# Finished rows inside the expert tiles: the tile of a row's higher expert gathers the residual, adds, normalises and stores

## The chip, the cores and the metric

One core of a Trainium2 chip runs the whole program. Times are device microseconds of one execution. TensorE does matrix products and transposes, VectorE and ScalarE work on 128 partitions, GpSimd issues the indirect DMAs (rows picked by a column of indices), and SyncE issues the plain ones. All matrix products are in fp32r on operands split into a high and a low part, three products for one.

## The reference

One layer of a decoder for 2048 prompt tokens and 8 x 8 sample tokens with 1024 features: a mixer (not touched by this change), a residual, then a hierarchical mixture of experts and a last normalisation. What matters here:

```python
# router: best of 4 groups (softmax p1), then the best 2 of its 4 experts
flat = g_idx * EXPERTS_PER_GROUP + e_idx            # two different experts of 16 per token
gates = sum(one_hot(flat) * softmax(v2) * p_top)
a = t @ w_gate[e];  b = t @ w_up[e]                  # 1024 -> 256 each
hid = silu(a) * b * gate
out = hid @ w_down[e]                                # 256 -> 1024
x = x + g2 * (sum over the token's two experts)      # x: the residual after the mixer
y = x * rsqrt(mean(x * x) + EPS) * final_norm_g      # last normalisation
```

`g2` is one row for all prompt tokens and one per sample sequence. `y_prompt` and `y_sample` are the outputs in question.

## The kernel before, in words

The stages follow one another: `front` and `middle` (the mixer, up to about 714 us), `routing`, `experts`, `final_norm`. `middle` leaves `h2_d` (the experts' input rows) and `acc_d` in HBM: `acc_d` holds the residual rows of the prompt, zeros for the sample rows, and 128 spare rows behind them.

`routing` sorts the 2 x 2112 (token, expert) pairs by expert into tiles of 128 slots; each expert begins a new tile. VectorE does this in a chain of small steps, each waiting for the one before (`ch.link`). A matrix product with one-hot columns turns it into `R.idx` (slot to token), `R.gate` and `R.to` (slot to row of `acc_d`; an empty slot writes into a spare row). In this input there are 43 tiles of 16 experts, two or three each. `R.tab` holds each tile's expert and a code: bit 0 set in the first tile of an expert, bit 1 when the next tile begins one.

`experts` is a software pipeline over tiles, two per turn of a loop with a bound from the data. In TensorE's order, iteration s is: `gate_up(s)` with the transposes of tile s-1's hidden values in its middle, `turn(s+1)` (transposes of the gathered rows), `down(s-1)`. VectorE: `hidden_lo(s-1)`, `hidden(s)`, `x_lo_of(s+1)`, `out(s-1)` (L2351: the down product times the row of `g2`, into `osb`), then by the code the low parts of the next weights (L2322, three quarters of gate/up after the last tile of an expert, one quarter and L2328, the down weights, after the first). ScalarE does the high parts and SiLU in the same order. Each engine is in order, so a wait stops all that is behind it.

GpSimd, iteration g: `gather(g)` (a copy of the index column L1893, then the indirect DMA L1896) once `turn(g-2)` is done, then `scatter(g-4)`: a copy of the column (L2221), a wait for `out(g-4)`, a wait for the landing of the scatter before, and the indirect DMA L2228, which adds 128 rows of 4 KB into `acc_d`:

```python
pool.wait_ge(oev, OEV0 + t + 1)
pool.wait_ge(added, 16 * t)
```

The wait keeps two scatters from adding to one row at the same time. SyncE loads expert e+2's gate, up (1 MB each) and down weights (1 MB) when the buffers of expert e are split; both are double-buffered.

`final_norm` begins when all engines have ended `experts`. SyncE loads the 16 prompt tiles and the sample rows from `acc_d`; per tile ScalarE takes the sum of squares (L2491) and the root (L2494), VectorE the mean, the reciprocal and the product (L2508 to L2512), and SyncE stores `y`. For samples `acc_d` holds only the experts' sum, so these rows are first multiplied by their `g2` and added to `x2s_d`.

## Time and profile before

| | us |
|---|---|
| median of three runs (lowest, highest) | 1266.79 (1263.98, 1268.75) |
| profiled execution, its own time | 1266.45 |
| its span, first to last instruction | 1264.7 |
| stretch of the expert tiles, first to last scatter | 796.5 to 1201.2 |
| first load of the last stage to the end | 1211.5 to 1264.7 |

The profile is one execution. A page sums up busy time by engine and line; other views give the instructions in order of time, who waited for whom, and the chain of work that ended last. "idle before <- X" names what released an engine. A scatter or gather on GpSimd has two times: the time the engine needs to issue it (its row), and the later landing of its data, which shows only where somebody waits for it. TensorE's clock has two levels, 1.2 and 2.4 GHz; the granted clock is a share of the upper.

### The profile page before, as it was taken

The numbers are of one execution on the slowest core, as the hardware profiler recorded it, in microseconds if no ns is written. First come the engines' busy times: TensorE is split into PE (matmuls) and PEld (weight loads), VectorE is DVE, ScalarE is ACT, GpSimd is POOL, SyncE is SP. The second block draws the span as 40 slices with busy tenths as digits, with TensorE's granted clock in tenths as the row PEclk, the third lists the DMA queues.
The fourth block names the chain that finished last, engine by engine and source line by source line (L and its number), as shares of the span: only waits on it lengthen the run. The fifth ranks groups of instructions, "written<-read, shape, count | busy, mean of one in ns | idle before, by whom it ended". The sixth has DMA issues, their size and how long they took to land. (4 is left out here: it accounts for less than half of the span.)

```text
span 1264.7 us, 18067 instructions
## 1 busy us (share of the span) xinstructions
PE 1050.4 (83%) x5424; PEld 798.6 (63%) x5425; DVE 759.8 (60%) x1238; ACT 513.6 (41%) x764; POOL 261.1 (21%) x316
## 2 busy tenths in 40 slices
PE   4599999997488979999998335999999999999800
PEld 2266767675256758777877234877887778778600
DVE  2746566650389954378887694555666555564335
ACT  2522333311152325345664303554565445543224
POOL 0025343442130000000000001333333323232200
PEclk9799999998788989998999666999999999999955
DMA  9814646483684449476666527697899878755479
GB/s 294 323 37 118 195 128 185 130 267 116 182 139 128 157 142 274 148 210 221 212 218 233 179 73 248 157 276 215 219 288 267 222 221 224 215 104 105 76 223 374
DMA packets 175748, 244.74 MB, mean 194 GB/s; under 512 B 70775, under 2 KB 130887, under 8 KB 174615
## 3 DMA queue, kind: packets, MB, share of 16 engines
q1 hardware_dynamic: 150921, 180.32, 45.0%
q0 software_dynamic: 12528, 45.62, 15.9%
q10 hardware_dynamic: 12246, 18.14, 4.1%
q8 instruction: 29, 0.48, 0.2%
q14 instruction: 24, 0.20, 0.0%
HBM read 167.79 MB, written 75.84 MB: 193 GB/s over the span
## 5 line engine op out<-in xcount | busy, mean ns | idle before, releaser
L120 PE MATMUL experts_psGU<-weights_we_hi,experts_x_hi 128*128 (+1 forms) x344 | 145.1, 422 | 8.6 <-DVE experts_x_lo L2332 6.1
L122 PE MATMUL experts_psGU<-weights_we_lo,experts_x_hi 128*128 (+1 forms) x344 | 137.6, 400 | 0.0
L121 PE MATMUL experts_psGU<-weights_we_hi,experts_x_lo 128*128 (+1 forms) x344 | 137.5, 400 | 0.0
L2228 POOL DMA_INDIRECT acc_d<-experts_o_sb,experts_to_col x43 | 75.5, 1756 | 154.8 <-DMA acc_d<-experts_o_sb,experts_to_col 71.9
L120 PE MATMUL front_psM<-front_hT_hi,front_w_hi 128*128 128x512 f32 x256 | 105.1, 411 | 0.0
L121 PE MATMUL front_psM<-front_hT_hi,front_w_lo 128*128 128x512 f32 x256 | 100.0, 391 | 0.0
L122 PE MATMUL front_psM<-front_hT_lo,front_w_hi 128*128 128x512 f32 x256 | 99.9, 390 | 0.0
L120 PEld LDWEIGHTS experts_psGU<-weights_we_hi,experts_x_hi 128*128 128x128 f32 x344 | 65.7, 191 | 34.5 <-issue 22.6
L2332 DVE TENSOR_TENSOR experts_x_lo<-experts_psX,experts_x_hi 128x1024 fp32r<-128x1024 f32 x44 | 53.9, 1225 | 44.7 <-ACT experts_x_hi L2264 44.7
L122 PEld LDWEIGHTS experts_psGU<-weights_we_lo,experts_x_hi 128*128 128x128 f32 x344 | 65.6, 191 | 15.7
L121 PEld LDWEIGHTS experts_psGU<-weights_we_hi,experts_x_lo 128*128 128x128 f32 x344 | 66.0, 192 | 12.2
L120 PE MATMUL experts_psD<-weights_wd_hi,experts_hT_hi 128*128 x172 | 72.1, 419 | 1.8 <-DVE experts_hT_lo L2344 1.8
L2338 DVE SCALAR_TENSOR_TENSOR experts_hid<-experts_sg_e,all_gate,experts_psGU 128x256 f32<-128x256 f32 x43 | 20.7, 480 | 84.6 <-ACT experts_sg_e L2270 84.6
L2322 DVE TENSOR_TENSOR weights_we_lo<-weights_we_raw,weights_we_hi (+1 forms) x60 | 70.7, 1219 | 0.0
L2351 DVE TENSOR_TENSOR experts_o_sb<-experts_psD,experts_g2r 128x1024 f32<-128x1024 f32 x43 | 52.7, 1225 | 27.0 <-PE experts_psD L122 27.0
L2264 ACT CAST experts_x_hi<-experts_psX 128x1024 fp32r<-128x1024 f32 x44 | 44.7, 1016 | 59.6 <-DMA experts_g<-mod_d 38.6
L122 PE MATMUL experts_psD<-weights_wd_lo,experts_hT_hi 128*128 x172 | 68.6, 399 | 0.0
L121 PE MATMUL experts_psD<-weights_wd_hi,experts_hT_lo 128*128 x172 | 68.6, 399 | 0.0
L1979 POOL IOTA routing_io_i<- 128x128 int32 x1 | 0.2, 235 | 330.7 <-POOLq L111 330.7
L120 PE MATMUL middle_psO<-middle_ws_hi,middle_m_hi 128*128 128x512 f32 (+1 forms) x136 | 56.6, 416 | 4.8 <-DVE middle_m_lo L1732 4.8
L120 PE MATMUL middle_psO<-middle_wp_hi,middle_mp_hi 128*128 128x512 f32 (+1 forms) x136 | 55.3, 407 | 5.8 <-DVE middle_mp_lo L1674 5.8
L2255 ACT CAST weights_we_hi<-weights_we_raw (+1 forms) x60 | 59.6, 1042 | 0.0
(438 smaller groups left out, 2452.8 us busy)
## 6 DMA issues: line engine op xcount, KB each, us to landing
front_raw<-in_w_ada SPq DMA_DIRECT2D x32, 512.0 KB, 4.0
weights_we_raw<-in_exp_w_gate SPq DMA_DIRECT2D x16, 1024.0 KB
weights_we_raw<-in_exp_w_up SPq DMA_DIRECT2D x16, 1024.0 KB
weights_wd_raw<-in_exp_w_down SPq DMA_DIRECT2D x16, 1024.0 KB, 13.2
front_raw<-in_w_ada SPq DMA_DIRECT2D x8, 1024.0 KB, 11.8
front_xraw<-in_x_prompt SPq DMA_DIRECT2D x4, 2048.0 KB, 9.8
part_d<-middle_ev ACTq DMA_DIRECT2D x16, 512.0 KB, 2.8
middle_xt<-in_x_prompt SPq DMA_DIRECT2D x16, 512.0 KB, 4.6
```

The lines of the kernel that those rows point to most:

```text
L120: pe.matmul(out, l_hi, r_hi, start=start, stop=False)
L121: pe.matmul(out, l_lo, r_hi, start=False, stop=False)
L122: return pe.matmul(out, l_hi, r_lo, start=False, stop=stop)
L1979: pool.iota(io_i[:], [[1, P]], base=0, channel_multiplier=0).then_inc(con, 1)
L2228: pool.indirect_dma_start(acc_d, bass.IndirectOffsetOnAxis(tc[:, u, :], 0), osb[:, u, :], None, compute_op=ALU.add).then_inc(added, 16)
L2255: act.copy(w_hi[:, u, q, :], wraw[:, u, q, :]).then_inc(whi, 1)
L2264: act.copy(x_hi[:, u], psX[:].rearrange("p (k n) -> p k n", k=KD)).then_inc(xhi, 1)
L2322: dve.tensor_tensor(w_lo[:, u, q, :], wraw[:, u, q, :], w_hi[:, u, q, :].bitcast(F32), ALU.subtract).then_inc(wlo, 1)
L2332: dve.tensor_tensor(x_lo[:, u], psX[:].rearrange("p (k n) -> p k n", k=KD), x_hi[:, u].bitcast(F32), ALU.subtract).then_inc(xlo, 1)
L2338: dve.scalar_tensor_tensor(out=hid[:, u, :], in0=sg[:], scalar=R.gate[:, bass.ds(t, 1)], in1=psG[:, u, FH:2 * FH], op0=ALU.mult, op1=ALU.m ...
L2351: dve.tensor_tensor(osb[:, u, :], psD[:], g2r[:, u, :], ALU.mult).then_inc(oev, 1)
```

## The change

A token has two experts. The tile that holds its expert with the higher number comes later; there the row is finished. Routing marks these slots: the number of a token gets 4096 added in its later slot, and `R.done` holds the token for slots that finish a prompt row and 8191 for all others. An indirect DMA with a bounds check skips indices that are out of bounds. `R.to` sends a prompt row to `acc_d` only from its earlier tile; in its later tile the slot goes to a spare row. Samples are still added twice.

Per tile GpSimd gets two more indirect DMAs: `residual(t)` gathers the rows of `acc_d` named by `done` into `xa`, and `store(t)` writes the normalised rows to `y_prompt`. `residual(t)` waits until all scatters before tile t have landed. VectorE gets `whole` (`osb` + `xa`), `mean`, `rstd` and `normed`, ScalarE `square` (in two halves, through a PSUM tile) and, once per two tiles, `root`. Only the 64 sample rows keep a last stage, at the end of `experts`. The raw down weights have one buffer (the first expert's second one lies over `rows`), `g2r` has one, and the down load is issued an expert later. The final gains are loaded at the start of `experts`.

```diff
-        self.draw = k.sb(st, "wd_raw", [P, 2, FQ, D])
+        self.draw = k.sb(st, "wd_raw", [P, FQ, D])
...
+        self.draw_in = k.sem("wd_in")
+        self.rows = k.sb(st, "r", [P, 2, D])
+        self.draw1 = k.over("wd_raw1", [P, FQ, D], "r")
...
-    def load(self, sp, a, e):
+    def load_up(self, sp, a, e):
         u = e % 2
         if e >= 2:
             sp.wait_ge(self.wlo, 4 * (e - 1))
         for i, n in enumerate(("exp_w_gate", "exp_w_up")):
             sp.dma_start(self.wraw[:, u, :, i * FH:(i + 1) * FH], a[n][0, e].rearrange("(k p) f -> p k f", p=P)
                          ).then_inc(self.raw_in[u], 16)
+    def load_down(self, sp, a, e):
         if e >= 2:
-            sp.wait_ge(self.dlo, e - 1)
-        sp.dma_start(self.draw[:, u], a["exp_w_down"][0, e].rearrange("(k p) d -> p k d", p=P)
-                     ).then_inc(self.draw_in[u], 16)
+            sp.wait_ge(self.dlo, e)
+        sp.dma_start(self.raw_down(e), a["exp_w_down"][0, e].rearrange("(k p) d -> p k d", p=P)
+                     ).then_inc(self.draw_in, 16)
+    def raw_down(self, e):
+        return self.draw1[:] if isinstance(e, int) and e == 1 else self.draw[:]
...
+LATER = 4096.0
+NOWHERE = 8191.0
+INV_ROOT_D = 1.0 / 32.0
...
+                tt(late[:], km[:, 0], km[:, 1], ALU.is_lt)
+                for i, (from_, f) in enumerate(((tk_f, LATER), (tk4, -LATER))):
+                    ch.link(dve.scalar_tensor_tensor(out=tkl[:, :, i:i + 1].rearrange("p t a -> p (t a)"), in0=late[:],
+                                                     scalar=f, in1=from_[:], op0=ALU.mult, op1=ALU.add))
+                ch.link(dve.memset(tkl[TS:P, NT - 1:NT, :], 0.0))
...
+                row, taken, to, tok, last = tk_f[:, 0:1], n_sl[:, 0, :], n_sl[:, 1, :], n_sl[:, 2, :], n_sl[:, 3, :]
+                ts(last, psS[:, 0:NCOL], LATER, None, ALU.is_ge)
+                ch.link(dve.scalar_tensor_tensor(out=tok, in0=last, scalar=-LATER, in1=psS[:, 0:NCOL],
+                                                 op0=ALU.mult, op1=ALU.add))
+                dve.tensor_copy(R.idx[:], tok).then_inc(idx_ok, 1)
                 cp(R.gate[:], psS[:, NCOL:2 * NCOL])
-                row, taken, to = tk_f[:, 0:1], n_sl[:, 0, :], n_sl[:, 1, :]
+                ts(R.prompt[:], tok, float(TP), None, ALU.is_lt)
+                ts(R.sample[:], R.prompt[:], -1.0, 1.0, ALU.mult, ALU.add)
+                tt(last, last, R.prompt[:], ALU.mult)
                 ts(taken, R.gate[:], 0.0, None, ALU.is_gt)
-                ts(to, psS[:, 0:NCOL], row, float(TOK), ALU.subtract, ALU.subtract)
+                tt(taken, taken, last, ALU.is_gt)
+                ts(to, tok, row, float(TOK), ALU.subtract, ALU.subtract)
                 tt(to, to, taken, ALU.mult)
                 ts(to, to, row, float(TOK), ALU.add, ALU.add)
                 cp(R.to[:], to)
-                ts(R.prompt[:], psS[:, 0:NCOL], float(TP), None, ALU.is_lt)
-                ts(R.sample[:], R.prompt[:], -1.0, 1.0, ALU.mult, ALU.add)
+                ts(tok, tok, NOWHERE, None, ALU.subtract)
+                tt(tok, tok, last, ALU.mult)
+                ts(tok, tok, NOWHERE, None, ALU.add)
+                cp(R.done[:], tok)
...
+                        W.load_up(sp, a, e + 2)
+                    if 1 <= e < NE - 1:
+                        W.load_down(sp, a, e + 1)
+                sp.wait_ge(wlo, 4 * NE)
+                sp.dma_start(x2[:], x2s_d[:, :]).then_inc(s_in, 16)
+                sp.dma_start(g2s[:], mod_d[1:ROWS, 5 * D:6 * D].unsqueeze(1).broadcast_to([NSEQ, LSEQ, D])
+                             ).then_inc(s_in, 16)
+                sp.wait_ge(all_added, 1)
+                sp.dma_start(xs[:], acc_d[TP:TOK, :]).then_inc(xs_in, 16)
+                sp.wait_ge(s_done, 1)
+                sp.dma_start(o["y_sample"].rearrange("b t d -> (b t) d"), ys[:]).then_inc(s_out, 16)
+                sp.wait_ge(s_out, 16)
...
                     pool.wait_ge(oev, OEV0 + t + 1)
+                    pool.wait_ge(xa_in, 16 * t + 16)
                     if not isinstance(t, int) or t:
-                        pool.wait_ge(added, 16 * t)
                         pool.sem_inc(freed, 1)
                     pool.sem_inc(fence, 1)
                     pool.indirect_dma_start(acc_d, bass.IndirectOffsetOnAxis(tc[:, u, :], 0), osb[:, u, :], None,
                                             compute_op=ALU.add).then_inc(added, 16)
 
-                for t in range(2, 6):
-                    pool.wait_ge(xt_ps, t - 1)
-                    W.gather(pool, R, h2_d, t, t % 2)
-                    if t >= 4:
-                        scatter(t - 4, t % 2)
-                with pool.Fori(6, last + 1, 2) as t:
+                def residual(t):
+                    pool.wait_ge(xa_in, 16 * t + 16)
+                    pool.tensor_copy(fc[:], R.done[:, bass.ds(t, 1)]).then_inc(fc_ok, 1)
+                    pool.wait_ge(fc_ok, t + 2)
+                    pool.wait_ge(r_ok, t + 1)
+                    if not isinstance(t, int) or t:
+                        pool.wait_ge(added, 16 * t)
+                    pool.sem_inc(fence, 1)
+                    pool.indirect_dma_start(xa[:], None, acc_d, bass.IndirectOffsetOnAxis(fc[:], 0),
+                                            bounds_check=TOK - 1, oob_is_err=False).then_inc(xa_in, 16)
+                def stored(t):
+                    pool.wait_ge(y_out, 16 * (t + 1))
+                    pool.sem_inc(yfreed, 1)
+                def store(t, u):
+                    pool.tensor_copy(yc[:], R.done[:, bass.ds(t, 1)]).then_inc(yc_ok, 1)
+                    pool.wait_ge(yc_ok, t + 1)
+                    pool.wait_ge(y_ok, t + 4)
+                    pool.sem_inc(fence, 1)
+                    pool.indirect_dma_start(o["y_prompt"][0], bass.IndirectOffsetOnAxis(yc[:], 0), y[:, u, :], None,
+                                            bounds_check=TP - 1, oob_is_err=False).then_inc(y_out, 16)
...
+                with pool.Fori(8, last + 1, 2) as t:
                     for d in range(2):
                         pool.wait_ge(xt_ps, t + d - 1)
                         W.gather(pool, R, h2_d, t + d, d)
+                        stored(t + d - 8)
                         scatter(t + d - 4, d)
-                end = pool.value_load(R.tab[0:1, 1 + 2 * NCOL:], min_val=NE - 2, max_val=MAXT - 2)
-                for d in range(3):
-                    scatter(end + d, d % 2)
-                pool.wait_ge(added, end * 16 + 48)
+                        store(t + d - 7, 1 - d)
+                        residual(t + d - 3)
...
+                scatter(end + 6, 0)
+                stored(end + 3)
+                store(end + 4, 0)
+                pool.wait_ge(added, end * 16 + 112)
+                pool.sem_inc(all_added, 1)
+                stored(end + 4)
+                store(end + 5, 1)
+                stored(end + 5)
+                store(end + 6, 0)
+                stored(end + 6)
...
-                def gate_rows(t, u):
-                    act.wait_ge(oev, OEV0 + t - 1)
-                    act.activation(g2r[:, u, :], g2[:], ACT.Identity, bias=R.sample[:, bass.ds(t, 1)],
+                def gate_rows(t):
+                    act.wait_ge(oev, OEV0 + t)
+                    act.activation(g2r[:], g2[:], ACT.Identity, bias=R.sample[:, bass.ds(t, 1)],
                                    scale=R.prompt[:, bass.ds(t, 1)]).then_inc(g2_row, 1)
 
-                act.wait_ge(g2_in, 16)
+                def square(t, u):
+                    act.wait_ge(r_ok, t + 2)
+                    for h in range(2):
+                        act.wait_ge(sq, 2 * t + 4 + h)
+                        act.activation(junk[:], rows[:, u, h * BLK:(h + 1) * BLK], ACT.Square, scale=INV_ROOT_D,
+                                       accum_out=ss[:, 4 * h, u:u + 1]).then_inc(sq, 1)
+                def root(n):
+                    act.wait_ge(ms, n)
+                    act.activation(ss[:, 2, :], ss[:, 1, :], ACT.Sqrt).then_inc(rt, 2)
+                act.sem_inc(sq, 2)
+                act.wait_ge(g2_in, 32)
                 x_hi_of(0, 0)
...
+                        if d == 0:
+                            root(t + 1)
                         hidden_hi(s - 1)
                         silu(s, u)
                         x_hi_of(s + 1, 1 - u)
-                        gate_rows(s - 1, 1 - u)
+                        gate_rows(s - 1)
+                        square(s - 2, u)
...
-                    dve.tensor_tensor(osb[:, u, :], psD[:], g2r[:, u, :], ALU.mult).then_inc(oev, 1)
+                    dve.wait_ge(r_ok, t + 1)
+                    dve.tensor_tensor(osb[:, u, :], psD[:], g2r[:], ALU.mult).then_inc(oev, 1)
+                def whole(t, u):
+                    dve.wait_ge(xa_in, 16 * t + 32)
+                    dve.wait_ge(y_ok, t + 2)
+                    dve.wait_ge(oev, OEV0 + t + 1)
+                    dve.tensor_tensor(rows[:, u, :], osb[:, u, :], xa[:], ALU.add).then_inc(r_ok, 1)
+                def mean(n):
+                    dve.wait_ge(sq, 2 * n)
+                    dve.scalar_tensor_tensor(out=ss[:, 1, :], in0=ss[:, 0, :], scalar=EPS, in1=ss[:, 4, :],
+                                             op0=ALU.add, op1=ALU.add).then_inc(ms, 2)
+                def rstd(n):
+                    dve.wait_ge(rt, n)
+                    dve.reciprocal(ss[:, 3, :], ss[:, 2, :]).then_inc(rs, 2)
+                def normed(t, u, n):
+                    dve.wait_ge(rs, n)
+                    dve.wait_ge(yfreed, YFREED0 + t - 1)
+                    dve.scalar_tensor_tensor(out=y[:, u, :], in0=rows[:, u, :], scalar=ss[:, 3, u:u + 1], in1=gn[:],
+                                             op0=ALU.mult, op1=ALU.mult).then_inc(y_ok, 1)
...
+                        if d == 0:
+                            mean(t)
+                        else:
+                            normed(s - 4, u, t + 1)
                         hidden_lo(s - 1)
+                        if d == 0:
+                            rstd(t + 1)
+                            normed(s - 4, u, t + 1)
+                        whole(s - 2, u)
...
                 out(last, 0)
+                whole(last, 0)
+                mean(last + 3)
+                rstd(last + 4)
+                normed(last - 1, 1, last + 4)
+                normed(last, 0, last + 4)
...
-def final_norm(k, a, o, acc_d, x2s_d, mod_d):
...
-            experts(k, a, h2_d, acc_d, mod_d, R, W)
-        final_norm(k, a, o, acc_d, x2s_d, mod_d)
+            experts(k, a, o, h2_d, acc_d, x2s_d, mod_d, R, W)
```

## Rows read from the trace of the kernel before

**Rows 1.** The page: busy us, share of the span and instructions of an engine.

```profile
PE 1050.4 (83%) x5424; PEld 798.6 (63%) x5425; DVE 759.8 (60%) x1238; ACT 513.6 (41%) x764; POOL 261.1 (21%) x316
```

**Rows 2.** Stretches: length, busy us per engine, granted clock, DMA share, GB/s.

```profile
799.00:1205.00 406.00, 395.17 (x1880) 314.91 (x1878) 231.02 (x235) 198.75 (x235) 128.61 (x162) 0.99 0.75 198
...
1211.00:1264.70 53.70, 0.00 (x0) 0.00 (x0) 28.21 (x53) 22.51 (x52) 0.00 (x0) 0.50 0.95 342
...
558.00:572.00 14.00, 9.78 (x45) 7.76 (x44) 10.57 (x11) 8.27 (x10) 0.00 (x0) 0.91 0.75 263
...
765.00:785.00 20.00, 13.45 (x47) 10.66 (x48) 9.52 (x8) 9.27 (x9) 2.31 (x4) 0.67 0.72 241
```

**Rows 3.** GpSimd in order of time: start, us, instruction, idle before and its releaser.

```profile
796.53 1.63 POOL L2228 DMA_INDIRECT acc_d<-experts_o_sb,experts_to_col  x1 [2.68 <-DVE experts_o_sb L2351]
...
816.02 1.59 POOL L2228 DMA_INDIRECT acc_d<-experts_o_sb,experts_to_col  x1 [2.74 <-issue]
...
820.63 0.18 POOL L1893 COPY weights_idx_col<-all_idx 128x1 int32 x1 [3.03 <-PE experts_psX L2389]
...
821.60 1.01 POOL L1896 DMA_INDIRECT weights_xg<-h_d,weights_idx_col  x1 [0.79 <-POOL weights_idx_col L1893]
...
827.74 1.66 POOL L2228 DMA_INDIRECT acc_d<-experts_o_sb,experts_to_col  x1 [4.93 <-DMA acc_d<-experts_o_sb,experts_to_col]
...
1087.81 1.59 POOL L2228 DMA_INDIRECT acc_d<-experts_o_sb,experts_to_col  x1 [2.75 <-issue]
...
1098.57 1.59 POOL L2228 DMA_INDIRECT acc_d<-experts_o_sb,experts_to_col  x1 [3.97 <-DMA acc_d<-experts_o_sb,experts_to_col]
...
1194.03 1.56 POOL L2228 DMA_INDIRECT acc_d<-experts_o_sb,experts_to_col  x1 [7.73 <-DVE experts_o_sb L2351]
...
1201.17 1.56 POOL L2228 DMA_INDIRECT acc_d<-experts_o_sb,experts_to_col  x1 [5.38 <-DMA acc_d<-experts_o_sb,experts_to_col]
```

**Rows 4.** Waits of the expert tiles: us in total, times, longest.

```profile
POOL acc_d L2228 <- DMA acc_d<-experts_o_sb,experts_to_col: 71.9, 17, 6.3
```

**Rows 5.** Groups by line and shape, from 730 on: busy us, mean ns | idle before.

```profile
L2228 POOL DMA_INDIRECT acc_d<-experts_o_sb,experts_to_col x43 | 75.5, 1756 | 154.8 <-DMA acc_d<-experts_o_sb,experts_to_col 71.9 <-issue 61.6 <-DVE experts_o_sb L2351 21.4
...
L2512 DVE SCALAR_TENSOR_TENSOR final_norm_y<-final_norm_x,final_norm_ss,final_norm_gn 128x1024 f32<-128x1024 f32 x16 | 20.6, 1285 | 0.6
...
L2491 ACT ACTIVATE final_norm_junk<-final_norm_x 128x1024 bf16<-128x1024 f32 x16 | 16.6, 1040 | 0.0
...
L2491 ACT ACTIVATION_READ_ACCUMULATOR final_norm_junk<-final_norm_x 128x1 f32 x16 | 3.0, 186 | 0.0
...
L2494 ACT ACT_TABLE_LOAD x1 | 1.3, 1283 | 0.0
```

**Rows 6.** The chain that ended last: start, us, what.

```profile
1219.67 1.23 DVE final_norm_x L2503
```

**Rows 7.** DMA issues: number, KB each, median us from issue to landing.

```profile
final_norm_x<-acc_d SPq DMA_DIRECT2D x1, 256.0 KB, 3.4
...
h_d<-middle_h SPq DMA_DIRECT2D x1, 256.0 KB, 2.9
...
final_norm_gn<-in_final_norm_g SPq DMA_DIRECT2D x1, 512.0 KB, 7.4
```

**Rows 8.** VectorE in order of time, one small step of routing.

```profile
754.46 0.20 DVE L2010 TENSOR_SCALAR routing_te<-routing_tf 1x52 f32<-1x52 f32 x1
```

**Rows 9.** SyncE in order of time, a load of an expert.

```profile
816.14 0.37 SPq L1904 DMA_DIRECT2D weights_we_raw<-in_exp_w_gate  x1
```

**Rows 10.** All engines in order of time: a split and a scatter.

```profile
835.37 2.29 DVE L2328 TENSOR_TENSOR weights_wd_lo<-weights_wd_raw,weights_wd_hi  x1
...
835.55 3.58 POOL L2228 DMA_INDIRECT acc_d<-experts_o_sb,experts_to_col  x1 [2.92 <-DMA acc_d<-experts_o_sb,experts_to_col]
```

**Rows 11.** VectorE in order of time, at the end of an expert.

```profile
1105.95 3.52 DVE L2322 TENSOR_TENSOR weights_we_lo<-weights_we_raw,weights_we_hi  x3
...
1109.39 0.41 DVE L2344 TENSOR_TENSOR experts_hT_lo<-experts_psHT,experts_hT_hi 128x256 fp32r<-128x256 f32 x1
```

202 lines of the change are left out of this document (111 added, 91 removed).

## The prediction

> **What bounds the kernel now.** I read the page's busy times first, then the stretches, then GpSimd's instructions in order of time. The page has TensorE busy for 1050.4 us [rows 1]. In the stretch 799 to 1205, the expert tiles, TensorE is busy for 395 of 406 us at a granted clock of 0.99 and VectorE for 231; in the last stage, from 1211 on, TensorE does nothing and the DMA engines are 95% busy [rows 2]. So the experts are bound by TensorE, and the last stage by DMA and by the chain of VectorE and ScalarE. The change empties the second and puts its work beside the first, where only TensorE looks full. The question is what a tile's period becomes.
>
> The period now: the first scatter-add starts at 796.53, the last (the 43rd) at 1201.17 [rows 3]: 404.6 us for 42 periods, 9.63 each. GpSimd keeps this pace although it waits for earlier scatters, 71.9 us over 17 waits [rows 4], because a scatter waits only for that of the tile before, which has had a whole period to land.
>
> **The last stage: what goes.** From the start of the last scatter to the end of the span are 1264.7 - 1201.2 = 63.5 us [rows 2, 3]. After the change there follow the scatter's landing (6.1: the quiet pair of scatters below is 7.14 apart, less 1.0 for the launch), the read of 64 sample rows (3.4 and 0.5 to issue), multiply and add (1.23 each), the squares in two halves (1.4: two times 0.52 and 0.19 for the accumulator), a small step, root and reciprocal (0.6), the normalising product (1.29), and a store of 256 KB (2.9, 0.5 to issue, and signals) [rows 5 to 7]: 6.1 + 3.9 + 2.5 + 1.4 + 0.6 + 1.3 + 4.0 = 19.8. The last prompt tile's own end runs beside it: residual landed, added, two squares, table load and root, two products is some 9 us, its store 4 to 8 more behind the serial queue, 17 at most. Gain 63.5 - 19.8 = 44 us.
>
> **The start: what comes.** Routing gets about 15 more small VectorE steps in a chain, at 0.20 each [rows 8]: 3 us. ScalarE's first copy now also waits for the final norm's gains, a broadcast of 512 KB that took 7.4 in a busy queue [rows 7]; it is issued just behind the broadcast of the same size that the copy waits for already, so I take 2 (bounds 0 to 7). The memsets on GpSimd and VectorE lie in front of tile 0's waits of many us and cost nothing; uncovered they would be some 3. Start: +5.
>
> **GpSimd's round per tile: what moves onto the path.** In the new loop GpSimd does, in order: the gather of a later tile, `stored`, scatter(g-4), store(g-7), residual(g-3). `residual(g-3)` waits for `added` to reach 16*(g-3), and that count includes the scatter(g-4) issued just before. So each round holds a scatter's full flight, inside the engine that must also issue the next gather and the next scatter. Queued behind that wait are the residual gather itself and the next round's gather and scatter. VectorE waits for the residual in `whole`, and behind that in VectorE's order stand `hidden` and `x_lo_of`, for which TensorE's next gate/up product waits.
>
> The flight can be read where a scatter waited for the one before. With no weights on the way: starts at 1194.03 and 1201.17, 7.14 apart, the second released by the DMA [rows 3]. While 3 MB of weights load, whose first DMA is issued at 816.14 [rows 9]: starts at 816.02 and 827.74, 11.7 apart, and as last of this kind 1087.81 and 1098.57, 10.8 apart [rows 3]. Of the 17 pairs [rows 4] twelve are of the loaded kind, 10.8 to 12.9 with mean 11.4; five are 7.0 to 8.1 with mean 7.5. To this comes what GpSimd does between the launch that hung on the landing (now the residual's) and the next scatter: the residual's issue 1.0 (as a gather's), the next gather's column copy 0.18, 0.80 between, its issue 1.01, and copy and launch of the scatter 1.0 [rows 3]: 4.0. The store (0.2 + 0.8 + 1.0 to 1.6) lies inside the flight and is free while that is above 4.5.
>
> A round is then 7.3 + 4.0 = 11.3 without weights (7.3 is between the lowest pair and the mean of the five) and 11.4 + 4.0 = 15.4 with them. Twelve loads catch a scatter now, and I let them catch one each again: 12 x 15.4 + 30 x 11.3 = 524. The last three rounds have no gather, -6, and the last ten no load near, -2: 516. Against 404.6 that is +111 us.
>
> More issues on GpSimd beside more VectorE work have a price as well. At 835.37 VectorE splits the down weights, and the scatter that starts 0.18 later takes 3.58 [rows 10]; most take 1.59 as at 816.02 [rows 3], the mean of the 43 is 1.756 [rows 5], 0.16 above. I charge this once more per tile, for the residual: +7. Bounds: 0 (the gathers show none of it) and 1 us per tile, +42. The Trainium skill (SBUF — State Buffer, on the shared port of GpSimd and VectorE) has a VectorE operation with two SBUF inputs keep GpSimd from the port they share; the trace's 3.58 agrees, and `whole` and `normed` are both of that kind.
>
> Unseen is what `residual` and `store` with a bounds check cost to issue. Nearest rows: gather 1.0, scatter-add 1.6. At 0.5 the round falls by 0.5 (-21 over the stage), at 2.0 it rises by 1.0 (+42). I take the gather's. Their bytes (some 48 of 128 rows of a tile) are those that leave the last stage.
>
> **What the longer round hides.** VectorE gains `whole` 1.23, `normed` 1.29 and small steps of 0.3 per tile, +2.8; ScalarE the squares, 1.4, and per two tiles a root with two table loads of 1.28, also +2.8 [rows 5, 6]. At a period of 9.63 this would not fit where weights are split: VectorE already runs from the three splits at 1105.95 straight into the next `hT_lo` at 1109.39 with no idle [rows 11]. At 11.3 to 15.4 it fits and is charged nothing. If the cover goes, it costs some 1.2 us in each of 26 such tiles, 31 us (third rival). The single buffer of the down weights: load_down(e+1) is issued in the first tile of expert e-1 and needed in the first of e, at least two rounds later: nothing.
>
> **Sum.** The profiled run's own time is 1266.45 (the median of the runs is 1266.79, the same): 1266.45 - 44 + 5 + 111 + 7 = 1345.5. I say 1346. This case's own range is 1305 to 1395: issue -21 to +42, port -7 to +35, and loads that catch two scatters instead of one, +16 if a third do.
>
> **Rivals.**
> 1. TensorE stays the bound. If a scatter's flight were short enough, the round would stay under 9.63 and all that is added would be covered: 1266.45 - 44 + 5 = 1227, faster. It decides where the pairs of dependent starts fall below 9.63 - 4.0 = 5.6. For it: DMA is 75% busy there, not full [rows 2]. Against: all 128 rows of a tile are still written (those that don't add go to spare rows), and no pair was below 7.0. 8%. The Trainium skill (DMA: Bandwidth & Descriptors, anatomy of one DMA) gives 2 us plus bytes/436e3; by that, as an estimate, 512 KB would be down in 3.2, the round about 8.5 and the time this rival's. The trace disagrees with its 6.1.
> 2. The clock falls. TensorE will idle 2 to 6 us per round. Where it idled 4.2 of 14 us (558 to 572) the granted clock was 0.91, and 0.67 where it idled 6.5 of 20 in the first tiles [rows 2], so part of both ran at 1.2 GHz. A tile's 9.5 us of TensorE take 19 there. If ten tiles ran so, 10 x (19 - 12.3) = 67 more: 1413. For it: the idle time is certain. Against: in a round of 11.3 a short fall of the clock is still covered. 12%.
> 3. The flight is covered as in rival 1, but VectorE and ScalarE overflow where weights are split: 1227 + 31 = 1258, hardly a change. For it: [rows 11], no slack. Against: it needs rival 1's short flight. 12%.
> That the change doesn't do what it says has no hold in the diff: the last stage's loop over prompt tiles is gone.
>
> **Numbers.** Forecast 68%, rivals 8, 12 and 12. Range 1256 to 1400: it leaves out rival 1 (8%) and most of rival 2 (10%). About 0.5%, 6 us, is what a measurement of this kernel can tell from no change; faster by more: rival 1 and half of 3, 14%; within: the other half, 6%; slower: 80%.
>
> **What would show it.** In the changed kernel's trace: residual gathers on GpSimd released by the landing of acc_d in nearly all tiles, after 3 to 8 us; scatter starts 11 apart in quiet rounds and 15 where weights load; VectorE waiting in `whole` for the residual's landing; TensorE at some 75% in the expert stage; about 20 us from the last scatter to the end. It is wrong if scatter starts stay 9.6 to 10 apart: then the flight is hidden. If they are 11 apart while the waits are on GpSimd's issue and not on the DMA, issue cost or the port was the cause.

## The result, and the profile after

The changed kernel takes 1377.41 us (median of 4 runs, 1376.41 to 1377.93) where the kernel before takes 1265.40 beside it: a ratio of 1.0891, 95% interval 1.0858 to 1.0923. It is 112 us slower; 1346 was forecast, with 1305 to 1395 as that case's own range.

The page's busy line of the kernel after (engine, busy us, share of the span, instructions) stands against [rows 1]:

```profile
PE 1091.0 (79%) x5424; PEld 823.1 (60%) x5425; DVE 849.6 (62%) x1340; ACT 612.2 (44%) x959; POOL 417.8 (30%) x493
```

TensorE issues the same 5424 matmuls but is busy 41 us longer; that goes with the lower granted clock in the next rows. The stretches of the kernel after (length, busy us per engine, granted clock, DMA share, GB/s), against [rows 2], are those from the first scatter to the last and from there to the end:

```profile
808.00:1353.00 545.00, 435.60 (x1886) 338.99 (x1885) 335.28 (x363) 312.66 (x466) 274.32 (x327) 0.92 0.67 180
1353.00:1376.00 23.00, 0.00 (x0) 0.00 (x0) 6.95 (x9) 3.29 (x10) 6.00 (x7) 0.50 0.37 97
```

TensorE is busy in 80% of the expert stage, where it was 97%. The granted clock is 0.92, so part of the stage ran at 1.2 GHz and not at 2.4. No engine is full, and DMA is less busy than before. What sets the pace is seen in GpSimd's instructions in order of time. This is one round of the kernel after, from scatter to scatter, with no weight split in it (the last loads of weights were issued at 1122.83 to 1125.61, and the DMA engines are still 85% busy during this flight):

```profile
1130.28 1.61 POOL L2289 DMA_INDIRECT acc_d<-experts_o_sb,experts_to_col  x1 [0.98 <-POOL experts_to_col L2282]
1131.33 0.77 POOL L2311 COPY experts_y_col<-all_done 128x1 int32 x1
1133.03 1.00 POOL L2315 DMA_INDIRECT out_y_prompt<-experts_y,experts_y_col  x1 [0.94 <-POOL experts_y_col L2311]
1134.03 0.31 POOL L2295 COPY experts_from_col<-all_done 128x1 int32 x1
1138.67 1.06 POOL L2301 DMA_INDIRECT experts_xa<-acc_d,experts_from_col  x1 [4.33 <-DMA acc_d<-experts_o_sb,experts_to_col]
1139.73 0.20 POOL L1895 COPY weights_idx_col<-all_idx 128x1 int32 x1
1140.75 1.01 POOL L1898 DMA_INDIRECT weights_xg<-h_d,weights_idx_col  x1 [0.82 <-POOL weights_idx_col L1895]
1141.77 0.19 POOL L2282 COPY experts_to_col<-all_to 128x1 int32 x1
1142.88 1.62 POOL L2289 DMA_INDIRECT acc_d<-experts_o_sb,experts_to_col  x1 [0.92 <-POOL experts_to_col L2282]
```

The residual gather hangs 4.33 us on the landing of the scatter issued at 1130.28, the store fits inside that flight, and 4.21 us after the residual the next scatter starts: 8.39 + 4.21 = 12.60. None of GpSimd's instructions behind the residual is held up here, so 4.2 us is what this part takes by itself. Over the stage the groups of GpSimd's DMAs (count, busy us, mean ns, idle before and its releasers) show the wait in nearly every tile, and the mean issue of a scatter at 1841 ns where it was 1756 [rows 5]:

```profile
L2289 POOL DMA_INDIRECT acc_d<-experts_o_sb,experts_to_col x43 | 79.2, 1841 | 40.7 <-POOL experts_to_col L2282 33.8 <-DMA experts_xa<-acc_d,experts_from_col 4.9 <-issue 1.0
L2301 POOL DMA_INDIRECT experts_xa<-acc_d,experts_from_col x43 | 56.9, 1323 | 170.8 <-DMA acc_d<-experts_o_sb,experts_to_col 155.4 <-DVE weights_r L2503 13.2 <-DMA out_y_prompt<-experts_y,experts_y_col 2.2
```

The waits of the expert tiles, 850 to 1350 (us in total, times, longest), show more than that one:

```profile
DVE experts_y L2517 <- POOLq L2307: 60.8, 21, 6.7
ACT experts_junk L2405 <- DVE weights_r L2503: 60.0, 17, 5.8
DVE weights_r L2503 <- DMA experts_xa<-acc_d,experts_from_col: 53.2, 20, 4.3
ACT L2410 <- DVE experts_ss L2507: 38.6, 18, 4.0
```

`whole` waits for the residual (53.2), `normed` (experts_y) for GpSimd's signal that an output store has landed (60.8), and ScalarE's root for VectorE's `mean` (38.6). And the end, from the chain that ended last (start, us, what):

```profile
1352.73 6.19 DMA acc_d<-experts_o_sb,experts_to_col
1358.99 3.32 DMA experts_s_x<-acc_d
...
1362.40 1.23 DVE experts_s_x L2571
1363.65 1.23 DVE experts_s_x L2573
...
1367.13 1.28 DVE experts_s_y L2580
```

The spans differ by 1375.7 - 1264.7 = 111.0 us. The first scatter starts at 808.56 where it was 796.53 [rows 3]: +12.0. The last starts at 1352.73, so 42 rounds take 544.2 and not 404.6: +139.5, or 12.96 each for 9.63. From there to the end are 23.0 and not 63.5: -40.6 (a hundredth lost in rounding).

### The profile page after: what moved, and what is told of

Same layout as the page of the kernel before. It is cut to its first block and busy times, and to the rows that moved or that the text cites. A ratio compares the mean times of both kernels' runs of the same rounds, so it can differ in the third digit from the quotient of the medians.

```text
span 1375.7 us, 19266 instructions
## 1 busy us (share of the span) xinstructions
PE 1091.0 (79%) x5424; PEld 823.1 (60%) x5425; DVE 849.6 (62%) x1340; ACT 612.2 (44%) x959; POOL 417.8 (30%) x493
## 5 line engine op out<-in xcount | busy, mean ns | idle before, releaser
L120 PE MATMUL experts_psGU<-weights_we_hi,experts_x_hi 128*128 (+1 forms) x344 | 154.9, 450 | 74.2 <-issue 41.2
L122 PE MATMUL experts_psGU<-weights_we_lo,experts_x_hi 128*128 (+1 forms) x344 | 146.1, 425 | 0.0
L121 PE MATMUL experts_psGU<-weights_we_hi,experts_x_lo 128*128 (+1 forms) x344 | 145.6, 423 | 0.0
L120 PEld LDWEIGHTS experts_psGU<-weights_we_hi,experts_x_hi 128*128 128x128 f32 x344 | 71.3, 207 | 104.6 <-issue 91.3
L2301 POOL DMA_INDIRECT experts_xa<-acc_d,experts_from_col x43 | 56.9, 1323 | 170.8 <-DMA acc_d<-experts_o_sb,experts_to_col 155.4
L2517 DVE SCALAR_TENSOR_TENSOR experts_y<-weights_r,experts_ss,experts_gn 128x1024 f32<-128x1024 f32 x46 | 59.1, 1284 | 65.8 <-POOLq L2307 64.9
L2289 POOL DMA_INDIRECT acc_d<-experts_o_sb,experts_to_col x43 | 79.2, 1841 | 40.7 <-POOL experts_to_col L2282 33.8
L2503 DVE TENSOR_TENSOR weights_r<-experts_o_sb,experts_xa 128x1024 f32<-128x1024 f32 x44 | 53.9, 1224 | 55.3 <-DMA experts_xa<-acc_d,experts_from_col 54.1
L2405 ACT ACTIVATE experts_junk<-weights_r 128x512 f32<-128x512 f32 x88 | 52.7, 599 | 69.0 <-DVE weights_r L2503 67.4
L122 PEld LDWEIGHTS experts_psGU<-weights_we_lo,experts_x_hi 128*128 128x128 f32 x344 | 70.7, 206 | 17.7
L121 PEld LDWEIGHTS experts_psGU<-weights_we_hi,experts_x_lo 128*128 128x128 f32 x344 | 71.7, 208 | 13.7
L2467 DVE TENSOR_TENSOR weights_we_lo<-weights_we_raw,weights_we_hi (+1 forms) x60 | 70.8, 1221 | 12.2 <-ACT weights_we_hi L2372 11.6
```

The lines of the kernel that those rows point to most:

```text
L120: pe.matmul(out, l_hi, r_hi, start=start, stop=False)
L121: pe.matmul(out, l_lo, r_hi, start=False, stop=False)
L122: return pe.matmul(out, l_hi, r_lo, start=False, stop=stop)
L2289: pool.indirect_dma_start(acc_d, bass.IndirectOffsetOnAxis(tc[:, u, :], 0), osb[:, u, :], None, compute_op=ALU.add).then_inc(added, 16)
L2301: pool.indirect_dma_start(xa[:], None, acc_d, bass.IndirectOffsetOnAxis(fc[:], 0), bounds_check=TOK - 1, oob_is_err=False).then_inc(xa_in, 16)
L2405: act.activation(junk[:], rows[:, u, h * BLK:(h + 1) * BLK], ACT.Square, scale=INV_ROOT_D, accum_out=ss[:, 4 * h, u:u + 1]).then_inc(sq, 1)
```

## Experiments

"Rounds" below is the time from the first to the last scatter, for 42 rounds, of the profiled execution. It is one execution, and its own time can lie some us from the median of its kernel (e11, e8 and e5: 4.1, 3.7 and 2.7 above). All kernels ran beside the kernel before, which took 1264.5 to 1265.4 in each group. The theory at first was the prediction's: the flight of a scatter inside GpSimd's queue makes the round. The rival was that VectorE and ScalarE, charged nothing, or GpSimd's added issues, make it.

| kernel | median us | ratio (95%) | rounds us | each |
|---|---|---|---|---|
| before | 1265.4 | | 404.6 | 9.63 |
| after | 1377.41 | 1.0891 (1.0858 to 1.0923) | 544.2 | 12.96 |
| e1_no_wait | 1319.8 | 1.0445 (1.0421 to 1.0468) | 489.7 | 11.66 |
| e2_light_norm | 1355.64 | 1.0723 (1.0705 to 1.0741) | 525.8 | 12.52 |
| e3_wait_alone | 1292.79 | 1.0233 (1.0216 to 1.0250) | 434.4 | 10.34 |
| e4_gather_behind | 1352.15 | 1.0691 (1.0672 to 1.0709) | 522.1 | 12.43 |
| e5_nowait_light | 1293.37 | 1.0220 (1.0203 to 1.0238) | 463.7 | 11.04 |
| e6_nowait_one_table | 1317.84 | 1.0407 (1.0381 to 1.0433) | 488.5 | 11.63 |
| e7_issues_left | 1290.59 | 1.0202 (1.0185 to 1.0219) | 457.8 | 10.90 |
| e8_spare_unwritten | 1342.86 | 1.0612 (1.0595 to 1.0630) | 513.8 | 12.23 |
| e9_store_wait_later | 1275.23 | 1.0084 (1.0054 to 1.0113) | 445.5 | 10.61 |
| e10_issues_no_bytes | 1276.06 | 1.0101 (1.0060 to 1.0143) | 446.1 | 10.62 |
| e11_best_of_parts | 1303.23 | 1.0287 (1.0266 to 1.0307) | 475.6 | 11.32 |
| e12_two_idle_issues | 1288.52 | 1.0195 (1.0169 to 1.0220) | 422.1 | 10.05 |

**e1_no_wait: the flight taken out.**

```diff
 def residual(t):
-    if not isinstance(t, int) or t:
-        pool.wait_ge(added, 16 * t)
-    pool.indirect_dma_start(xa[:], None, acc_d, ...
+    pool.indirect_dma_start(xa[:], None, h2_d, ...
 def scatter(t, u):
     if not isinstance(t, int) or t:
+        pool.wait_ge(added, 16 * t)
         pool.sem_inc(freed, 1)
```

> The changed kernel, but the residual gather reads the rows of h2_d instead of acc_d, so it needs no landed scatter; a scatter waits for the scatter of the tile before, as in the kernel before. The finished prompt rows therefore get wrong residuals; every instruction and every byte stays. Flight theory (a scatter's full flight stands in GpSimd's round): the round falls from 12.96 us to what GpSimd needs to issue, 9.0 to 10.0, so 1377 - 3.1 x 42 = 1245 (1235 to 1275). Issue theory (four indirect DMAs per tile and their hold-ups by VectorE fill GpSimd): no change, 1365 to 1380. Load theory (VectorE and ScalarE work added per tile is the bound): no change, over 1350.

It took 57.6 us off and left 54 over the kernel before, although the last stage is still gone. That is outside the flight theory's range (1235 to 1275) and outside those of the two others. The flight is half of it, no more. What stands below is seen in the order of time of ScalarE, VectorE and GpSimd of this kernel, in a round with splits:

```profile
953.48 3.50 DVE L2466 TENSOR_TENSOR weights_we_lo<-weights_we_raw,weights_we_hi  x3 [0.23 <-ACT weights_we_hi L2371]
...
956.94 0.16 DVE L2506 SCALAR_TENSOR_TENSOR experts_ss<-experts_ss 128x2 f32<-128x2 f32 x1
957.18 1.28 ACT L2409 ACT_TABLE_LOAD   x1 [2.05 <-DVE experts_ss L2506]
...
958.97 0.42 DVE L2488 TENSOR_TENSOR experts_hT_lo<-experts_psHT,experts_hT_hi 128x256 fp32r<-128x256 f32 x1 [1.87 <-ACT experts_hT_hi L2392]
...
960.69 1.28 DVE L2516 SCALAR_TENSOR_TENSOR experts_y<-weights_r,experts_ss,experts_gn 128x1024 f32<-128x1024 f32 x1 [1.22 <-POOLq L2306]
960.77 1.24 POOL L2282 COPY experts_to_col<-all_to 128x1 int32 x1 [2.91 <-DMA out_y_prompt<-experts_y,experts_y_col]
...
962.06 1.23 DVE L2502 TENSOR_TENSOR weights_r<-experts_o_sb,experts_xa 128x1024 f32<-128x1024 f32 x1
...
963.20 0.47 DVE L2482 SCALAR_TENSOR_TENSOR experts_hid<-experts_sg_e,all_gate,experts_psGU 128x256 f32<-128x256 f32 x1
```

`mean` is late behind the splits, the root with its tables waits for it in front of `hidden_hi`, `normed` waits for a store's landing, and `hidden` comes 6.2 us after the splits. GpSimd's own instructions are stretched in the same round: the column copy at 960.77 takes 1.24 us beside `normed`, where it takes 0.19 in the round above. So three candidates were left: the width of the added work, the tables, and GpSimd's issues with the store's landing.

**e2_light_norm: the added steps of VectorE and ScalarE on 8 of their columns**, with the wait for the flight kept; y is zero but for these columns.

```diff
-    dve.tensor_tensor(rows[:, u, :], osb[:, u, :], xa[:], ALU.add).then_inc(r_ok, 1)
+    dve.tensor_tensor(rows[:, u, 0:8], osb[:, u, 0:8], xa[:, 0:8], ALU.add).then_inc(r_ok, 1)
```

The squares and the product in `normed` are cut alike.

> The changed kernel with its added VectorE and ScalarE work cut to 8 columns (add, squares, normalising product); instruction counts, waits, table loads and DMAs stay; the stored prompt rows are not computed beyond 8 columns. Flight theory: the round keeps the flight and loses only the hold-ups of GpSimd's issues by VectorE, 0.7 us of 12.96: 1377 - 0.7 x 42 = 1348 (1335 to 1377). Load theory: the round goes back to 9.63: 1377 - 140 = 1237. Issue theory: 1348 to 1377, as the flight theory.

22 us went, inside the flight theory's range and far from the load theory's 1237. With the flight in place the width was worth 0.44 us in each round, where the prediction charged nothing for VectorE and ScalarE and 7 us for GpSimd beside them. The trace shows where it came from. These are the same instructions of GpSimd, and the scatter's mean issue fell from 1841 ns to 1611; below it are the stages of the kernel after and of this one from first to last scatter (length, busy us per engine, granted clock, DMA share, GB/s):

```profile
L2289 POOL DMA_INDIRECT acc_d<-experts_o_sb,experts_to_col x43 | 69.3, 1611 | 40.7 <-POOL experts_to_col L2282 32.9 <-DMA experts_xa<-acc_d,experts_from_col 5.9 <-issue 1.0
808.56:1352.73 544.17, 435.04 (x1884) 338.56 (x1882) 335.00 (x363) 312.28 (x465) 274.05 (x326) 0.92 0.67 180
806.13:1331.94 525.81, 429.46 (x1894) 334.27 (x1892) 249.18 (x363) 278.97 (x470) 242.74 (x327) 0.94 0.70 186
```

GpSimd is busy 31 us less for the same work. Of the 18.4 us that the rounds lost, 15.6 went between residual and scatter (202.0 us to 186.4), the part in which GpSimd issues one DMA after the other; from scatter to residual the mean only fell from 8.15 to 8.08. So with the flight in place most of the width's cost in the rounds came through GpSimd's instructions, held up beside VectorE's.

**e3_wait_alone: the kernel before, with nothing but the wait.**

```diff
     pool.indirect_dma_start(acc_d, ..., compute_op=ALU.add).then_inc(added, 16)
+    pool.wait_ge(added, 16 * t + 16)
```

> The kernel before with one wait added: GpSimd waits for each scatter's own landing before it goes on to the next gather. No work, no DMA is added. Flight theory: a round becomes the flight (about 7.1 quiet, 11.3 with a load of weights) plus the gather and the scatter's launch (3.1): 12 x 14.4 + 30 x 10.2 = 479 for 42 rounds against 404.6, so 1266 + 74 = 1340 (1315 to 1360). Issue and load theories: nothing changes, 1266.

Only 28 us, where the theory wanted 74. GpSimd waits for nearly every scatter, but its two DMAs per tile leave room. Its instructions in order of time, in rounds with no split (this kernel issues neither residual nor store):

```profile
1129.41 1.59 POOL L2228 DMA_INDIRECT acc_d<-experts_o_sb,experts_to_col  x1 [0.97 <-POOL experts_to_col L2221]
1136.00 0.18 POOL L1893 COPY weights_idx_col<-all_idx 128x1 int32 x1 [5.00 <-DMA acc_d<-experts_o_sb,experts_to_col]
1136.98 1.00 POOL L1896 DMA_INDIRECT weights_xg<-h_d,weights_idx_col  x1 [0.80 <-POOL weights_idx_col L1893]
1137.98 0.20 POOL L2221 COPY experts_to_col<-all_to 128x1 int32 x1
1139.15 1.59 POOL L2228 DMA_INDIRECT acc_d<-experts_o_sb,experts_to_col  x1 [0.97 <-POOL experts_to_col L2221]
```

The landing is 6.59 after the issue and the round 9.74, just above TensorE's 9.63. In rounds like these the flight alone is covered: thirty of the 42 rounds take 9.6 in the mean, where the theory had 10.2. The twelve longest, as many as there are loads of weights in the stretch, take 11.6 to 14.0, in the mean 12.3 for the theory's 14.4, and they make up the whole cost: 12 x (12.3 - 9.6) = 32 us against the 29.7 that the rounds grew by.

**e4_gather_behind: the scatter ahead of the gather in a round**, so that the gather is issued within the flight.

```diff
-    pool.wait_ge(xt_ps, t + d - 1)
-    W.gather(pool, R, h2_d, t + d, d)
     stored(t + d - 8)
     scatter(t + d - 4, d)
+    pool.wait_ge(xt_ps, t + d - 1)
+    W.gather(pool, R, h2_d, t + d, d)
     store(t + d - 7, 1 - d)
     residual(t + d - 3)
```

> The changed kernel with one move: in GpSimd's loop the gather of the later tile is issued behind the scatter instead of ahead of it, so that its 2.0 us lie inside the scatter's flight. Flight theory: 2.0 us less in each of the 36 rounds of the loop: 1377 - 72 = 1305 (1295 to 1325). Issue theory: the same four issues, no change, 1377. Load theory: no change, 1377.

25 us went, not 72. The idle time of the residual on the landing fell from 155.4 us to 57.8, as it should, and the issues that fill it took its place: scatter to residual is now 8.59 and residual to scatter 3.84, which is 1.0 less and not 2.0. Part of the gain went into a wait that the gather had covered: `stored`, now right behind the residual, holds the scatter's column copy for 24.1 us in all.

**e5, e6, e7: beneath the flight.** All three have e1's edit. e5 has also e2's edit. e6 has, with full width, the root's function replaced by one that needs no other table (y's scale is then not the root). e7 has both.

```diff
-    act.activation(ss[:, 2, :], ss[:, 1, :], ACT.Sqrt).then_inc(rt, 2)
+    act.activation(ss[:, 2, :], ss[:, 1, :], ACT.Square).then_inc(rt, 2)
```

> The kernel after with the residual gather reading h2_d and not waiting for the scatter (as in e1_no_wait, 1319.8 us; y takes other rows) and with the added VectorE and ScalarE work cut to 8 of its columns (as in e2; y is left at zero but for these). All issues, waits between engines, the root and its two table loads stay. If with the flight gone it is the width of the added work on VectorE and ScalarE that holds the rounds at 11.7 us, 30 to 60 us go: 1265 to 1290, and rounds with no weight split come near 9.7. If it is the order (mean, root, two table loads in front of hidden_hi and silu, a chain over two engines), little goes: 1300 to 1315. If it is GpSimd's own four issues, nothing goes and the period in quiet rounds stays at its 9.9.

> The kernel after with the residual gather reading h2_d and not waiting for the scatter (as in e1_no_wait, 1319.8 us), and the root per two tiles replaced by a square, which needs no other table (y's scale is then not the root): the two loads of 1.28 us per two tiles and only these go; the step itself, its waits and its place stay. By the theory that they stand in the chain between hidden products and the hidden state of the next tile: up to 2.56 x 21 = 54 us where nothing covers them, and I expect half, 1290 to 1300. By the theory of the width: nothing, 1315 to 1320. By the theory of the issues: nothing.

> Both of the above in one: of the change there stay the routing's steps, the gains' load, all of GpSimd's issues with their DMAs and the small steps of VectorE and ScalarE. If the issues with their launches cost nothing by themselves, as the sum in the prediction had it but for 7 us of the port, the time is that of rival 1, 1227 to 1240. If GpSimd's round (four issues, some 7 to 8 us with gaps, longer while the port is held) is itself a bound near 9.6, it is 1250 to 1280, with TensorE waiting for gathers.

e5: the width is worth 26 us of the 54, which leaves the time just above the width theory's case. In the stages of e1 and of e5, first to last scatter, it shows on three engines (same columns as above):

```profile
804.70:1294.40 489.70, 415.61 (x1884) 324.02 (x1882) 335.48 (x363) 311.72 (x468) 298.97 (x326) 0.96 0.74 200
808.09:1271.82 463.73, 413.14 (x1892) 323.33 (x1890) 250.83 (x365) 278.08 (x471) 261.17 (x326) 0.97 0.78 210
```

VectorE loses 85 us of busy time, ScalarE 34 and GpSimd, whose instructions are the same, 38. So the edit takes away two things at once, the length of the steps in the chain of VectorE and ScalarE and the hold on GpSimd's instructions, and no run parts them. e6: its interval overlaps that of e1, so the table loads, 1.28 us each and two per pair of tiles, cost nothing that can be told; I had expected half of 54, and that theory fell. e7 hit neither of its two cases: with flight, width and tables gone the kernel is still at 1290.6, 64 above rival 1. GpSimd in order of time, in a round of e7 beside a weight load:

```profile
854.30 1.00 POOL L2314 DMA_INDIRECT out_y_prompt<-experts_y,experts_y_col  x1 [0.95 <-POOL experts_y_col L2310]
...
858.53 1.01 POOL L1898 DMA_INDIRECT weights_xg<-h_d,weights_idx_col  x1 [0.82 <-POOL weights_idx_col L1895]
863.42 0.19 POOL L2282 COPY experts_to_col<-all_to 128x1 int32 x1 [3.88 <-DMA out_y_prompt<-experts_y,experts_y_col]
864.53 1.59 POOL L2290 DMA_INDIRECT acc_d<-experts_o_sb,experts_to_col  x1 [0.92 <-DMA experts_xa<-h_d,experts_from_col]
```

The store issued at 854.30 landed 9 us later, and GpSimd stood in `stored` for it ahead of the scatter; in the prediction no wait inside a round but the residual's had been priced. Where nothing holds it, e7's round is 9.1 (1230.44 to 1239.53), set by the issues.

**e8_spare_unwritten: only rows that add something are written** (after, nothing else changed).

```diff
-    osb[:, u, :], None, compute_op=ALU.add).then_inc(added, 16)
+    osb[:, u, :], None, compute_op=ALU.add, bounds_check=TOK - 1, oob_is_err=False).then_inc(added, 16)
```

> The kernel after with a bounds check on the scatter-add, so that slots which add nothing are not written to the spare rows (nothing of the result changes). The 43 tiles hold about 3200 real rows of 5504 slots, so some 40% of the bytes go. By the theory of the flight (8.15 us from scatter to residual, of which 1 to 1.6 is the launch) the flight falls by up to 2 us a round: 1290 to 1320. If the flight is mostly fixed (latency, and what is queued ahead of it), the time is that of after within 10 us, 1367 to 1377; if the check makes the issue longer, slower than after.

34.5 us went. The expectation's count of rows was wrong: GpSimd's queue moved 48.8 MB where it moved 62.4, so 13.6 MB went, which is 3300 rows of 4 KB, 60% of the scatter's 5504 slots (a row's second addition goes to a spare row too). For that the gain is small and the time lies between the two cases: from scatter to residual the mean fell from 8.15 to 7.23. In seven rounds GpSimd no longer waited for the landing, and one of these was 9.3 long (910.18 to 919.45); in the 35 where it still did, the mean is 7.53 where it was 8.16. So most of a flight doesn't scale with its rows.

**e9, e10: which part of e7's rest.** e9 is e7 with `stored(t + d - 8)` moved behind `scatter(t + d - 4, d)`. e10 is e7 with `bounds_check=0` in residual and store, so that they move almost no row.

> e7_issues_left (1290.6 us: the flight, the width and the tables gone) with one line moved: GpSimd's wait for the landing of the output store (stored) stands behind the scatter, not ahead of it. In e7 the third-to-last part of a round beside weights is this wait: 3.88 us at 863.42, for a store issued at 854.30. If it is what makes the rounds beside weights 11 to 13 us long (quiet ones are 9.1), scatter and gather come earlier and 15 to 35 us go: 1255 to 1275. If VectorE's product that waits for the same landing (53.5 us in 21 waits) is what counts, or the issues' own time, it is within 8 us of 1290.

> e7_issues_left (1290.6 us) with the bounds of the residual gathers and of the output stores at row 0, so that almost no row is moved by either: GpSimd issues the same four DMAs per round and waits for their landings, but their bytes (some 48 of 128 rows a tile, read and written) are gone and they land early. By the theory that what is left are the landings of transfers beside the weights: 1230 to 1250, rounds of 9.6 to 9.9. By the theory that the issues themselves are too much (held launches, their column copies): within 8 us of 1290.

Each takes some 15 us, of which 12 lie in the rounds; the rest is ahead of the first scatter, where the edits change nothing (it starts 3.1 and 2.2 us earlier than in e7). e9 is at the edge of its case, with executions from 1269.7 to 1279.9: one line's place was worth 0.3 us a round. e10 lies between its two cases. That both give the same does not show one cause. In e9 the wait of the scatter's column copy for the store is gone (33.4 us to 1.9), but the scatter's waits for the residual's landing grew from 19.6 to 28.9, and it now waits 14.1 for the scatter before. In e10 the wait for the store is still 23.6 although almost no row is stored, and that for the residual's landing fell from 19.6 to 8.3. Whether the two add up was not run.

**e11_best_of_parts: e4's order with `stored` behind the gather, e8's bounds, and the gains on a semaphore of their own.**

```diff
-    sp.dma_start(gn[:], a["final_norm_g"]...).then_inc(g2_in, 16)
+    sp.dma_start(gn[:], a["final_norm_g"]...).then_inc(gn_in, 16)
-    act.wait_ge(g2_in, 32)
+    act.wait_ge(g2_in, 16)
```

> The kernel after, all of its result kept, with three edits: the scatter first in a round and the gather behind it (e4, -25 us alone), spare rows not written (e8, -35 alone), and the gains' broadcast on a semaphore of its own, for which only VectorE waits, just ahead of the loop (start -2 to -4). By the theory that flight and round add up: 1377 - 25 - 35 - 3 = 1314, and at best 1305. If the edits share one gain (a shorter flight uncovers the load of VectorE and ScalarE), 1325 to 1345. In neither case does it beat the kernel before, 1265, since e7 with all of this gone is still at 1290.

It came 74 us below the kernel after, where the three edits were priced at 63, and still 38 above the kernel before. The sum holds a fourth edit that was not priced, `stored` behind gather and scatter, so that the other three add up is not shown. No version of the change that was run beats the kernel before.

**e12_two_idle_issues: the kernel before with two more issues per tile that no other engine waits for.**

```diff
     compute_op=ALU.add).then_inc(added, 16)
+    for i in range(2):
+        if i == 0 and (not isinstance(t, int) or t):
+            pool.wait_ge(xa_in, 32 * t)
+        pool.tensor_copy(fc[:, i, :], R.idx[:, bass.ds(t, 1)]).then_inc(fc_ok, 1)
+        pool.wait_ge(fc_ok, 2 * t + i + 1)
+        pool.sem_inc(fence, 1)
+        pool.indirect_dma_start(xa[:, i, :], None, h2_d, bass.IndirectOffsetOnAxis(fc[:, i, :], 0),
+                                bounds_check=0, oob_is_err=False).then_inc(xa_in, 16)
```

> The kernel before with two more indirect gathers on GpSimd behind each scatter, from h2_d, with bounds that leave almost no row to move; nothing reads them, and GpSimd looks at their landing only a whole round later (nothing of the result changes). So GpSimd issues four DMAs per tile as in the kernel after, its round of issues being 9.1 us as in e7, and no other engine gets a wait, a step or bytes. If the issues are free while they fit under TensorE's 9.63: within 4 us of before, 1262 to 1270. If the four issues alone are what left e10 and e9 at 1276 (their count from the last stage's 40 us gained and start's 12 lost is 1237): 1290 to 1310, with gathers late at TensorE. Between, 1270 to 1290: in rounds beside weight splits the port holds an issue 1 to 2 us and the gather is late there alone.

The middle case, at its upper end: 23 us for issues that nobody reads (20 in the profiled execution: 17.4 in the rounds, 0.8 ahead of them and 2.0 behind). They are not quite idle. Empty slots have index 0, which is inside the bounds, so GpSimd's queue moved 56.2 MB where it moved 45.6, which is 23% of the added gathers' rows; and GpSimd waited 10.0 us for their landings. The stage from first to last scatter (same columns as above), and two of the waits between 850 and 1200 (us in total, times, longest):

```profile
797.32:1219.38 422.06, 397.94 (x1892) 315.10 (x1890) 230.91 (x236) 199.21 (x236) 263.57 (x331) 0.99 0.79 213
DVE experts_o_sb L2362 <- POOLq L2228: 40.6, 24, 3.3
PEld experts_psX L2400 <- DMA weights_xg<-h_d,weights_idx_col: 14.6, 9, 2.5
```

GpSimd is busy 264 us, where the 42 rounds before had 129, and its late signals (that a buffer of `osb` is free) and late gathers now stop VectorE's `out` and TensorE's transposes. VectorE and GpSimd in order of time show how a round gets too long:

```profile
1005.93 1.61 POOL L2230 DMA_INDIRECT acc_d<-experts_o_sb,experts_to_col  x1 [0.98 <-POOL experts_to_col L2223]
1006.36 1.22 DVE L2333 TENSOR_TENSOR weights_we_lo<-weights_we_raw,weights_we_hi  x1
1006.99 2.81 POOL L2235 COPY experts_from_col<-all_idx 128x1 int32 x1
1007.49 2.28 DVE L2339 TENSOR_TENSOR weights_wd_lo<-weights_wd_raw,weights_wd_hi  x1
```

A column copy took 2.81 us and ended 0.03 after the split of the down weights; in this place, begun inside the scatter's launch, it takes 0.75 in other rounds. Without such a hold the round of four issues is 8.83 (1170.32 to 1179.15), with it 10.91 (1005.93 to 1016.82), above TensorE's 9.63.

## Why the prediction was right, and where it was not

The length of a round was summed up along GpSimd's serial queue, and in the kernel after that queue does wait for a landing in nearly every round: the mechanism held. Of the 32 us that the sum of 1345.5 is short of 1377.4, 7 are in the start, 3.4 in the end and 21 in the rounds. What each part would give back if it were gone was priced badly: by the same theory e1 was to come at 1245, e3 at 1340 and e4 at 1305, and they came at 1320, 1293 and 1352, each outside its range.

1. **Start, +5.** Measured +12.0. Routing took 2.1 more (from its first VectorE step, 721.49, to the first split, 765.14, against 715.78 and 757.34); 3 was forecast. The first copy of ScalarE came 1.7 later relative to the splits for the gains, and in e11, without that wait, 0.0; 2 was forecast. 2.6 more lie between that copy and the first scatter, which was not in the sum. The other 5.7 stood before routing began, in code that the change doesn't touch; routing began at 715.8 to 718.1 in the three profiles without the change and at 717.5 to 722.6 in the eleven with it, so this part is not settled, and the first scatter of the eleven starts anywhere from 804.7 to 808.6.
2. **The last stage, -44.** Measured -40.6: 23.0 us after the last scatter and not 19.8. Landing 6.19, two steps of 1.23 and the product of 1.28 are as summed; the read took 3.4 for 3.9 and the squares 1.5 for 1.4. What was 3 short is the output's end, 1368.4 to 1375.7.
3. **The round, +111 and +7 for the port.** Measured +139.5. Its two parts as the trace shows them: scatter to residual 8.15 in the mean, 342 us in all (forecast 7.3 and, for twelve, 11.4, less 2: 354), and residual to scatter 202 (forecast 4.0 each, less 6 for the rounds without a gather, and 7 for the port: 169). The flight was sized well; beside weights it was mostly shorter than the pairs of [rows 3] gave (two rounds reach 11.2 and 11.4). The second part is 33 us too short, the largest error of the sum: 523 - 12 + 33 = 544. It is 4.93 in the 39 rounds that have a gather, and 4.20 where nothing is held, as at 1138.67. So 0.2 us a round was missing from the issues themselves, and the larger part is GpSimd held up: the residual gather takes up to 2.9 us for its 1.06. I had charged the port in one place only, 7 us; its stated bound of 42 would have held what came.
4. **"The flight is what makes the round": half right.** The waits (41 of 43 residuals, 3.8 us in the mean) and the chain (DMA 25% of the span, acc_d's scatter 22%) came out as written, TensorE at 80% for 75. Scatter starts 11 and 15 apart did not: half of them are above 12.7, and they spread from 9.1 to 15.6. But e1 shows that without the flight the round is 11.66, not 9.63, and e3 that the flight without the rest is 10.34. The term was right as a length and wrong as a price: of 139.5 us, the flight gives back 54.5.
5. **What the added work of VectorE and ScalarE costs: the step that failed.** The prediction had "At 11.3 to 15.4 it fits and is charged nothing", and +7 for GpSimd beside it. The width of that work costs 22 us with the flight (e2) and 26 without (e5 against e1). It doesn't overflow a round as a sum of busy times (335 of 545). With the flight in place it comes mostly through GpSimd, whose issues were held (15.6 of the 18.4 us in the rounds): there it is the +7 that was too small. With the flight gone GpSimd is busy 38 us less, and there stands also a chain in the trace of e1, splits to `mean` to root to `hidden_hi`, and `whole` and `normed` ahead of `hidden`; how much is due to each is not shown. Rival 3 had priced an overflow of VectorE at 31 and bound it to a short flight. Its size is near by luck, since with the flight in place the cost has another cause.
6. **The rivals.** Rival 1 needed the round of issues under 9.63: with the flight, the width and the tables removed and one more wait moved or shortened it is 10.6 (e9, e10), and two issues that nobody reads make 10.05 (e12). So no version run came near 1227, even with no flight in the queue. Rival 2: the clock did fall, to 0.92 over the stage, and TensorE was busy 41 us longer; as the flight and the chains held the rounds, this is not 41 us of time, and no run separates it.

Taken off in this order, the 139.5 us are: flight 54.5 (after to e1), width 26.0 (to e5), tables 5.9 (to e7), the store's wait 12.3 (to e9), and 40.9 left. Of the 5.9, some 3 are that the execution profiled for e5 was a long one; the medians have 2.8. Two added issues cost 17.4 by themselves (e12); if they cost the same here, which is not shown, 23 remain (small steps, their waits over two engines, bytes), and these stay open. In another order the shares differ, as e2 and e3 show: each cause hides part of the next.

One variant was not tried. A residual needs only the scatters of lower experts' tiles, which in most tiles are a round old. To wait for one scatter less leaves the read of acc_d unordered against the add that is in flight.

## What to carry to other kernels

When work moves from an idle stage beside a stage bound by one engine, price each serial queue as a whole round: four indirect issues on GpSimd were 8.8 us a round and 10.9 where a split held them, against a period of 9.63, before the data of the change was waited for. Price what the new work does to its neighbours too: cutting the added steps of VectorE and ScalarE took 31 us of busy time off GpSimd, whose instructions stayed the same (e2). A wait for a landing belongs as far behind its issue as the order allows, and ahead of no issue that another engine needs: one such line moved gave 12 us in the rounds (e9). And a removal experiment on the changed kernel (e1) should be paired with the same cause added alone to the kernel before (e3): 58 us and 28 us for the same flight told that its price depends on what else stands in the queue, which neither told alone.
